# One-core-per-token-block hybrid attention layer: a front cut in halves, another order of all steps, 18 instead of 12 low parts by GpSimd, loads spaced behind the first tile

## The diff under test

`ORDER` is written anew from the first word to the last. The first two tiles (`HALVED = 2`) are normalized, transposed and split in halves of 512 columns, with words of their own for the second half (`XU`); the first weight chunk is split in halves as well, and its cut now stands behind the first tile's copies on ScalarE and VectorE. The spread norm_g is copied in halves. The dummy matmuls are 20 instead of 14, no longer in a row ahead of `GB` but strewn over the front. The sync engine issues the first weight chunk after GpSimd's first fills, and the loads behind it only when the first tile has landed. Of the 62 low parts 18 instead of 12 go to GpSimd, 44 instead of 50 to VectorE. The first `G` copy waits for the last weighing of the first branch's heads.

```diff
@@ -123,35 +123,35 @@
 
 
 ORDER = """
-F F F NM0 F F F F GB Wl SQ0 F Wh F GC XT0 F F NM1 SQ1 F Wl F VN7:0 F Wh XT1 VN7:1 SQ2 NM2 NM3 SQ3 E VN3:0 XT2 E VN3:1 SQ4 NM4
-    XT3 Wh E Wl VN4:0 NM5 SQ5 Wl Wh GW VN4:1 XT4 SQ6 E VN5:0 VN5:1 SQ7 NM6 NM7 XT5 Wl Wh Q0:0 Wl Wh VN6:0 E VN6:1 XT6 XT7 Wl Wh
-    Wl Wh Q0:1 E Kslc.0:0 E Kslc.0:1 QE0 Kslc.1:0 E Wh QT0 Kslc.1:1 Wl VT:0 VT:1
-S0 E VTT N0 Ck.0:0 X0 Ck.1:0 VTE
...
-S14 T13 L13 PV12 X14 N14 Z0:0 E Wh PV13 T14
-S15 Wl Wl Wh L14 N15 Wp V0.2:0 Z0:1 X15 Wh T15 PV14 L15 V0.2:1 QT1 E V0.3:0 Wh V0.3:1 E QE1 O13
-S16 E Z1:0 Wp Wh Wh Wp ZT0 Wl PV15 Wp Wh X16 N16 O15 Z1:1
-S17 T16 K2.0:0 E X17 L16 Wh K2.0:1 Wh PV16 N17 G0 ZT1 G1
-S18 E T17 K2.1:0 X18 L17 K2.1:1 N18 Wp Wl
-S19 L18 PV17 E T18 V1.0:0 Wh V1.0:1 X19 Wl Wh PV18 N19 Wl E
...
-S22 Wh T21 Wl PV20 X22 Wh BRnsa.0:0 L21 N22 Wl E O21 BRnsa.0:1 Wp Wh PV21 Wh T22 X23
-S23 Wl Wh Wp MG2:0 N23 Wh MG3:0 PV22 Wh Wh L22 Wh T23 MG2:1 MG3:1 Wl Wl PV23 Wl Wh Wh Wl E L23 E Wp BRdil.0:0 Wl Wp BRdil.1:0
-    O23 BRdil.0:1 Wh BRdil.1:1 G3 BRnsa.1:0 Wl Wh TB Wl Wh E Wh Wl E MT0 MT1 ME0 E BRnsa.1:1 Wp WO.1:0 Wh MT2 Wh ME1 Wl WO.0:0
-    MT3 Wl WO.1:1 ME2 Wh WO.0:1 Wl WO.0:2 ME3 WO.0:3 Wh Wl WO.1:2 Wh Wl WO.1:3 Wh Wl E E
+F F F GB F SQ0 F NM0 GC F F XT0 F F XU0 Wh F F F SQ1 VN7:0 F F Wl NM1 F F Wl Wh XT1 SQ2 NM2 XU1 F F F E SQ3 F NM3 VN7:1
+    VN3:0 XT2 E NM4 SQ4 VN3:1 XT3 VN4:0 VN4:1 Wh SQ5 Wl NM5 Wl Wh E GW XT4 SQ6 VN5:0 E NM6 VN5:1 SQ7 NM7 Wh XT5 Wl Wl Q0:0
+    VN6:0 VN6:1 Wh XT6 XT7 Q0:1 Kslc.0:0 E Kslc.0:1 Kslc.1:0 Wl Wh E E QE0 E QT0 Kslc.1:1 Wh VT:0 E VT:1 Wl
+S0 Wl Wh VTE VTT Ck.1:0 Wh N0 X0 E L0
...
+S14 L13 PV12 X14 Wh N14 E Z0:0 PV13 Wl T14
+S15 Wl N15 L14 Wh V0.2:0 Z0:1 L15 X15 E Wh Wp T15 Wh E PV14 V0.2:1 QT1 V0.3:0 QE1 O13 V0.3:1 E Wh
+S16 Wh Z1:0 Wh Wp Wp Wl Wp X16 ZT0 N16 PV15 Z1:1 G0 E Wh
+S17 T16 O15 X17 L16 K2.0:0 G1 K2.0:1 ZT1 N17 L17 PV16 Wh
+S18 Wh T17 K2.1:0 K2.1:1 E X18 N18 Wp
+S19 L18 E PV17 Wp T18 V1.0:0 X19 Wh Wp N19 V1.0:1 MG1:0 Wl E PV18 Wh
...
+S22 T21 PV20 X22 Wh BRnsa.0:0 L21 N22 BRnsa.0:1 O21 Wp Wp PV21 E
+S23 Wp T22 Wh MG2:0 X23 Wh Wh MG3:0 Wl N23 Wh Wh Wh L22 Wl PV22 T23 BRdil.1:0 MG3:1 Wl Wl Wl Wh PV23 MG2:1 Wh Wp
+    BRdil.0:0 BRdil.0:1 Wh BRdil.1:1 L23 Wl BRnsa.1:0 O23 Wp Wp E Wh G3 Wl Wp Wh Wh Wl E MT0 Wh E BRnsa.1:1 E ME0 Wh MT1 Wp
+    Wl Wh WO.1:0 WO.0:0 MT2 TB MT3 E WO.0:1 ME1 Wh WO.0:2 ME2 WO.1:1 Wp Wh Wl ME3 Wh Wh Wl Wl Wl WO.0:3 WO.1:2 E E WO.1:3
 """
@@ -170,6 +170,7 @@
 
 
 NBANK = 4
+HALVED = 2
 
 
 def make_banks():
@@ -387,6 +388,7 @@
         s_wgate, s_gh, s_gl, s_gmm, s_gexp, s_gsum, s_gate = (
             sem(n) for n in ("s_wgate", "s_gh", "s_gl", "s_gmm", "s_gexp", "s_gsum", "s_gate"))
         s_wh, s_wl, s_used, s_unit, s_eh = (sem(n) for n in ("s_wh", "s_wl", "s_used", "s_unit", "s_eh"))
+        s_wh_half, s_wl_half = sem("s_wh_half"), sem("s_wl_half")
         s_free = [sem(f"s_free{b}") for b in range(NBANK)]
         s_qt, s_qh, s_ql = (sem(n) for n in ("s_qt", "s_qh", "s_ql"))
         s_shift, s_gel, s_tanh, s_hid = sem("s_shift"), sem("s_gel"), sem("s_tanh"), sem("s_hid")
@@ -497,8 +499,20 @@
                         sp.wait_ge(*ended(LAST_TOKENS))
                     sp.dma_start(loaded(c), w_chunks[c].rearrange("p (i c) -> p i c", c=QUARTER)).then_inc(s_raw[RAW[c]], 16)
 
-                for word in LOADS:
+                def landed(word):
                     n = int(word[1:])
+                    if word[0] == "w":
+                        return s_raw[RAW[n]], 16 * RAW[:n + 1].count(RAW[n])
+                    return s_x[n % 3], 16 * (n // 3 + 1)
+
+                for j, word in enumerate(LOADS):
+                    n = int(word[1:])
+                    if j == 1:
+
+                        sp.wait_ge(s_pad, 1)
+                    if j == 2:
+
+                        sp.wait_ge(*landed(LOADS[0]))
                     if word[0] == "w":
                         load_chunk(n)
                         continue
@@ -579,7 +593,8 @@
 
                     if n == 0:
                         pe.wait_ge(s_ident, 2)
-                        pe.wait_ge(s_xn_half, 1)
+                    if n < HALVED:
+                        pe.wait_ge(s_xn_half, n + 1)
                     else:
                         pe.wait_ge(s_xn, n + 1)
                     if n == 1:
@@ -588,9 +603,9 @@
                     if n >= 2:
                         pe.wait_ge(s_xl, n - 1)
                     for k in range(KT):
-                        if n == 0 and k == KT // 2:
+                        if n < HALVED and k == KT // 2:
                             last.then_inc(s_turn_half, 1)
-                            pe.wait_ge(s_xn, 1)
+                            pe.wait_ge(s_xn, n + 1)
                         last = nc.tensor.transpose(ps[:, 2 + 2 * (n % 2) + k // 4, (k % 4) * P:(k % 4 + 1) * P],
                                                    xn[n % 2][:, k * P:(k + 1) * P], ident[:, :])
                     last.then_inc(s_turn, 1)
@@ -647,15 +662,21 @@
                                 last.then_inc(s_used, 1)
                     elif kind == "VN":
                         t = u[1]
-                        if t == OWN and part == 0:
-                            pe.wait_ge(s_xl_half, 1)
+                        n = TILE_ORDER.index(t)
+                        if n < HALVED and part == 0:
+                            pe.wait_ge(s_xl_half, n + 1)
                         else:
-                            pe.wait_ge(s_xl, TILE_ORDER.index(t) + 1)
+                            pe.wait_ge(s_xl, n + 1)
                         c = unit_chunk(u, part)
                         high, low = high_low(c)
-                        pe.wait_ge(*low_cut(c))
+                        if c == 0 and t == OWN:
+                            pe.wait_ge(s_wl_half, 1)
+                        else:
+                            pe.wait_ge(*low_cut(c))
                         rows = slice(t * P, (t + 1) * P)
                         for k in range(part * KT // 2, (part + 1) * KT // 2):
+                            if c == 0 and t == OWN and k == 2:
+                                pe.wait_ge(*low_cut(c))
                             cols = slice(k % 4 * 2 * P, (k % 4 + 1) * 2 * P)
                             last = three(ps[:, b, 0:2 * P], xh[:, k, rows], xl[:, k, rows], high[:, cols], low[:, cols], k == 0, k == KT - 1)
                     elif kind == "VT":
@@ -845,6 +866,10 @@
                     if SLOT_BEFORE[c] is not None:
                         act.wait_ge(*slot_free(c))
                     given, high, _ = cut_operands(c)
+                    if c == 0:
+                        nc.scalar.activation(high[:, 0:2, :], given[:, 0:2, :], ACT.Copy).then_inc(s_wh_half, 1)
+                        nc.scalar.activation(high[:, 2:4, :], given[:, 2:4, :], ACT.Copy).then_inc(s_wh, 1)
+                        return
                     nc.scalar.activation(high, given, ACT.Copy).then_inc(s_wh, 1)
 
                 def evict(u):
@@ -942,20 +967,25 @@
                         square_sum(step[1])
                     elif step[0] == "GC":
 
+                        act.wait_ge(s_xn_half, 1)
+                        nc.scalar.activation(norm_gb[:, 0:HALF], ps[:, 4, :], ACT.Copy)
                         act.wait_ge(s_xn, 1)
-                        nc.scalar.activation(norm_gb[:, :], ps[:, 4:6, :].rearrange("p b c -> p (b c)"), ACT.Copy).then_inc(s_const, 1)
+                        nc.scalar.activation(norm_gb[:, HALF:D], ps[:, 5, :], ACT.Copy).then_inc(s_const, 1)
                     elif step[0] == "XT":
                         n = step[1]
                         t, bank = TILE_ORDER[n], 2 + 2 * (n % 2)
-                        if n == 0:
-                            act.wait_ge(s_turn_half, 1)
-                            nc.scalar.activation(xh[:, 0:4, t * P:(t + 1) * P], ps[:, 2, :].rearrange("p (k t) -> p k t", t=P), ACT.Copy).then_inc(s_xh_half, 1)
-                            act.wait_ge(s_turn, 1)
-                            nc.scalar.activation(xh[:, 4:8, t * P:(t + 1) * P], ps[:, 3, :].rearrange("p (k t) -> p k t", t=P), ACT.Copy).then_inc(s_xh, 1)
+                        if n < HALVED:
+                            act.wait_ge(s_turn_half, n + 1)
+                            nc.scalar.activation(xh[:, 0:4, t * P:(t + 1) * P], ps[:, bank, :].rearrange("p (k t) -> p k t", t=P), ACT.Copy).then_inc(s_xh_half, 1)
                             continue
                         act.wait_ge(s_turn, n + 1)
                         nc.scalar.activation(xh[:, :, t * P:(t + 1) * P], ps[:, bank:bank + 2, :].rearrange("p b (k t) -> p (b k) t", t=P),
                                              ACT.Copy).then_inc(s_xh, 1)
+                    elif step[0] == "XU":
+                        n = step[1]
+                        t, bank = TILE_ORDER[n], 3 + 2 * (n % 2)
+                        act.wait_ge(s_turn, n + 1)
```

(70 more changed lines are left out.)

## What the kernel has to compute

```python
def hybrid_layer(xn, w_in, ...):                 # xn = rmsnorm(x), 1024 tokens x 1024
    proj = jnp.einsum('bsd,dc->bsc', xn, w_in)   # queries, keys, values, gates of both branches
    o_nsa = nsa_attention(...)                   # 8 heads: compressed, selected and window attention, gated
    o_nsa = o_nsa.reshape(B, S, NSA_WIDTH) * jax.nn.silu(z_n)
    o_dil = dilated_attention(...)               # 8 heads, three dilated windows merged by log-sum-exp
    o_dil = o_dil.reshape(B, S, DIL_WIDTH) * jax.nn.silu(z_d)
    mg = jax.nn.sigmoid(mg.reshape(B, S, 2, D_MODEL))
    merged = (mg[:, :, 0] * jnp.einsum('bsc,cd->bsd', o_nsa, w_br_nsa)
              + mg[:, :, 1] * jnp.einsum('bsc,cd->bsd', o_dil, w_br_dil))
    return jnp.einsum('bsd,de->bse', merged, w_out)

def reference(...):                              # DEPTH = 1
    h = x + hybrid_layer(rmsnorm(x, norm_g[0]), ...)
    return rmsnorm(h, final_g)
```

## Baseline

| what | value |
|---|---|
| time, median of 3 runs | 318.34 us (317.68 to 319.04) |
| the profiled execution's own time | 319.22 us |
| its span, slowest core (core 1) | 317.5 us |
| the other cores | 314.6 to 315.8 us |
| TensorE busy | 304.0 us, 96% |
| VectorE busy | 222.5 us, 70% |
| ScalarE busy | 204.5 us, 64% |
| GpSimd busy | 42.9 us, 14% |
| chain that ended last | TensorE 82%, VectorE 7%, ScalarE 5%, DMA 2% |
| TensorE busy in 10 to 15 us, granted clock | 2.51 of 5.00 us, 0.87 |
| TensorE busy in 15 to 20 us, granted clock | 4.20 of 5.00 us, 0.79 |
| TensorE busy in 50 to 250 us | 199.70 of 200.00 us |
| TensorE busy in 250 to 280, 280 to 300, 300 to 310 us | 28.87, 18.91, 9.71 us |
| TensorE busy in 310 to 318 us | 1.62 of 8.00 us |

### Profiler output for the unedited kernel

The page is one execution under the profiler, slowest core; times in us unless marked ns, Lnnn a source line. Parts: engine busy times, 40 slices in busy tenths (PEclk is TensorE's granted clock), DMA queues, the critical chain, the costliest instruction groups (busy, mean ns, idle before and its releaser), DMA issues.

```text
span 317.5 us, 4861 instructions; the slowest of 8 cores (314.6 to 317.5 us)
## 1 busy us (share of the span) xinstructions
PE 304.0 (96%) x1823; PEld 267.6 (84%) x1823; DVE 222.5 (70%) x408; ACT 204.5 (64%) x342; POOL 42.9 (14%) x40
## 2 busy tenths in 40 slices
PE   8689999999999999999999999999999999998992
PEld 6589988889988888887899999889999888786771
DVE  2769971648978877988688837656813556887994
ACT  3669865645554554947683674888644377897752
POOL 2020510000000001000000063330033100446400
PEclk9899999999999999999999999999999999999997
DMA  7838684200212240412413251522306306999901
GB/s 177 286 91 312 219 233 166 66 3 0 86 49 68 66 159 22 132 68 79 148 51 123 73 194 67 200 67 68 117 17 199 132 2 180 279 291 310 309 23 68
DMA packets 16361, 41.26 MB, mean 130 GB/s; under 512 B 1665, under 2 KB 7969, under 8 KB 16210
## 3 DMA queue, kind: packets, MB, share of 16 engines
q1 hardware_dynamic: 14832, 37.03, 36.9%
q0 software_dynamic: 1008, 2.83, 2.9%
q10 hardware_dynamic: 498, 1.09, 1.1%
HBM read 40.42 MB, written 0.52 MB: 129 GB/s over the span
## 4 chain that ended last, share of the span: by engine, by line
PE 82%; DVE 7%; ACT 5%; DMA 2%; issue 2%; SPq 0%; ACTq 0%; DVEq 0%
PE ps L574 20%; PE ps L576 20%; PE ps L575 20%; PE ps L783 6%; PE ps L752 6%; PE ps L740 3%; PE ps L739 3%; DMA raw<-in_w_chunks 2%; PE ps L594 2%; DVE wl L1036 1%; ACT ka L879 1%; DVE kb L1056 1%; PE ps L697 1%; DVE pt L1249 1%; ACT prob L994 0%
## 5 line engine op out<-in xcount | busy, mean ns | idle before, releaser
L574 PE MATMUL ps<-wh,xh 128*128 128x256 f32 (+1 forms) x224 | 71.1, 317 | 3.0 <-DVE xl L1189 2.1
L575 PE MATMUL ps<-wl,xh 128*128 128x256 f32 (+1 forms) x224 | 69.5, 310 | 0.0
L576 PE MATMUL ps<-wh,xl 128*128 128x256 f32 (+1 forms) x224 | 69.5, 310 | 0.0
L848 ACT ACTIVATE wh<-raw 128x1024 fp32r<-128x1024 f32 x48 | 49.8, 1055 | 17.2 <-PE ps L576 13.0
L574 PE MATMUL ps<-xh,wh 128*128 128x512 f32 (+2 forms) x136 | 52.5, 386 | 0.1
L576 PE MATMUL ps<-xh,wl 128*128 128x512 f32 (+2 forms) x136 | 51.4, 378 | 0.0
L575 PE MATMUL ps<-xl,wh 128*128 128x512 f32 (+2 forms) x136 | 51.3, 377 | 0.0
L1036 DVE TENSOR_TENSOR wl<-raw,wh 128x1024 fp32r<-128x1024 f32 x39 | 48.5, 1249 | 3.2 <-ACT wh L848 3.1
L574 PEld LDWEIGHTS ps<-wh,xh 128*128 128x128 f32 x224 | 42.8, 191 | 5.9 <-DVE xl L1189 2.3
L576 PEld LDWEIGHTS ps<-wh,xl 128*128 128x128 f32 x224 | 42.7, 191 | 2.3
L575 PEld LDWEIGHTS ps<-wl,xh 128*128 128x128 f32 x224 | 42.8, 191 | 1.8
(11 more groups left out here) (214 smaller groups left out, 481.4 us busy)
## 6 DMA issues: line engine op xcount, KB each, us to landing
raw<-in_w_chunks SPq DMA_DIRECT2D x50, 512.0 KB, 4.1
xt<-in_x SPq DMA_DIRECT2D x8, 512.0 KB, 6.2
over_h<-in_w_chunks SPq DMA_DIRECT2D x6, 512.0 KB, 6.7
over_l<-in_w_chunks SPq DMA_DIRECT2D x6, 512.0 KB, 7.3
w<-in_w POOLq DMA_DIRECT2D x1, 1024.0 KB, 10.5
table<-in_tab_slc POOLq DMA_DIRECT2D x1, 512.0 KB, 3.8
table<-in_tab_dil ACTq DMA_DIRECT2D x1, 512.0 KB, 4.0
x_own<-in_x POOLq DMA_DIRECT2D x1, 512.0 KB, 4.2
```

The costliest lines, as they stand in the source:

```text
L574: nc.tensor.matmul(dst, lh, rh, start=first, stop=False, skip_group_check=True)
L575: nc.tensor.matmul(dst, lh, rl, start=False, stop=False, skip_group_check=True)
L576: return nc.tensor.matmul(dst, ll, rh, start=False, stop=last, skip_group_check=True)
L848: nc.scalar.activation(high, given, ACT.Copy).then_inc(s_wh, 1)
```

## Timing with the edit

New time over old: 1.0216, so slower.

The changed kernel takes 325.02 us (median of 4 runs, 324.53 to 325.41) where the kernel before takes 318.19 (317.68 to 319.04): a ratio of 1.0216, 95% interval 1.0198 to 1.0233. It is slower by 6.8 us. In some executions the cores of one die ran at a lower granted clock and the kernel took 351 to 355 us; no time and no ratio in this document uses them.

What follows compares the result with a forecast made beforehand. The prediction took TensorE to bound the kernel: 318.3 - 2.5 (front) + 0.6 (front gain lost to busy VectorE, 30 to 40 us) - 0.8 (waits near the end) = 315.6 us, range 313.5 to 318.3.

Steps and rivals of the forecast that it cites:

- the 2.5 us in the front: Front: first projection 1.3 us earlier, then shorter steps for the second tile at a better clock another 1.2 us.
- the 0.8 us of waits near the end: Near the end: the new order may take away 0.8 of 2.2 us of TensorE waits (1.1, 0.6 and 0.5).
- six more low parts by GpSimd are neutral: Between 20 and 250 us TensorE hardly waits, so six low parts moved to GpSimd cannot give much.
- The first tile was to land about 1 us sooner: Front: later loads held back bring the first tile about 1 us sooner; the spread of norm_g takes half away.
- The first projection was to start 1.3 us sooner: Front: the first projection, starting at 12.26 us after 2.08 us of waiting, was put 1.3 us earlier.
- The second tile's products were to start 2.5 us sooner: Front: products starting at 19.25 us gain 1.3 us from the first projection and 1.2 from shorter steps and better clock.
- the strongest way to the slower side: Low clock lasts longer without dummies before norm_g's spread; late GpSimd low parts open 4 us waits: 320 us; slower 0.10.
- a step that the prediction counted as a gain: Front: first weights come well before 9.03 us, their cut no longer ahead of the tile's copies; no separate size.
- TensorE bounds the kernel: Whole kernel: TensorE is busy for 304.0 of 317.5 us and hardly waits between 20 and 250 us.

## Review

### Why the prediction was wrong

The prediction was 315.6 us, faster than the kernel before by 2.7; measured were 325.02 against 318.19. It went wrong in two terms of its sum, the 2.5 us in the front and the 0.8 us of waits near the end, and in what it took for granted about GpSimd.

**The main cause.** Near the end GpSimd's subtractions hold VectorE. A subtraction of 128x1024 floats takes GpSimd 2.4 us, and an instruction of VectorE with both operands in SBUF that starts meanwhile stands until it is over. Two additions of 64x128 took 3.42 us instead of 0.60 (0.84 in the kernel before, where they were briefly held too), two of 128x256 took 2.16 and 2.17 instead of 0.42, a low part 2.98 instead of 1.22. They lie between the last attention head and the output product, where TensorE has little else queued. TensorE waited 2.6 us for the first and 2.2 us for the others. Between these waits it ran 3.6 us at a granted clock of 0.53, which added nothing: in a run with four more dummies in front, four cores kept the full clock there, waited 2.6 us instead of 1.0 for the next held addition, and were no further. With the last six GpSimd subtractions cut down to 8 columns, the rest left out, the kernel took 319.0 us, with subtractions of full size that nobody waits for put back it took 325.6, and with fills of the same length in their place 318.9. So 6.0 of the 6.8 us come from these six instructions, and from what a subtraction does and a fill does not: it reads SBUF. The Trainium skill says the same in "SBUF — State Buffer", section "Who interferes with whom": a VectorE instruction with two SBUF inputs contends with a GpSimd instruction that reads SBUF, not with one that only writes it, and the ports that they share are an exclusive lock, so that the order of issue decides who blocks. The trace and these runs agree on each point.

**The step that six more low parts by GpSimd are neutral.** The prediction held that they could not give much, and took only their lateness for a danger (4 us of waits, 320 us). The danger was real, the way was another. When the last six low parts were made ready at once and GpSimd did subtractions for nobody behind them, none could be late, and the loss was all there. In the kernel before, one more low part on GpSimd, ready before TensorE had run out of other work, cost 2.7 us (321.06 us, ratio 1.0086, 1.0050 to 1.0122).

**The step that the waits near the end shrink by 0.8 us.** The prediction read three waits of 1.1, 0.6 and 0.5 us and hoped that a new order would remove some. The wait for the split attention output of the dilated branch grew from 1.1 to 2.6 us instead. The new order by itself saved little: with the order kept and the six subtractions small, that wait was gone, but others of 1.1 and 0.5 us stood near the end, on three cores a third of 0.4 to 0.8 us, and TensorE finished 0.1 us ahead of the kernel before.

**The step that the front gives 2.5 us.** It gave nothing: on the mean of eight cores TensorE was level with the kernel before at 47 us. The first tile was to land about 1 us sooner with the later loads held back; it came 0.18 us sooner (4.76 us, not 4.94). The first projection was to start 1.3 us sooner; it started 0.74 later (11.85, not 11.11). The second tile's products were to start 2.5 us sooner; they started 0.1 later (17.45, not 17.34), though the wait of 0.6 us ahead of them was gone. Two of the readings were those of one core: it had the latest start of the eight (12.26 us against a mean of 11.11), and the lower granted clock from 10 to 20 us (0.87 and 0.79) stood on that core alone, the other seven had 1.00, so there was little clock to win.

Two things ate what the halves saved. One is the clock of TensorE, which the change was to help: with three dummies instead of seven ahead of the spread of norm_g, its four matmuls took 3.70 us on the mean, not 2.66, the dummy matmuls between it and the first transposes started about 0.2 us apart on four cores, not 0.11, and the transposes, queued behind them, started at 8.55 us, not 7.68. With the four dummies put back they started at 7.69 and the first projection at 11.07 us, and TensorE was 0.9 us ahead of the kernel before at 47 us. That the dummies gone ahead of the spread would keep the clock low was named as part of the strongest way to the slower side, and that part held. The other is a step that the prediction counted as a gain: the cut of the first weight chunk no longer stands ahead of the tile's copies. On all eight cores the first projection then waited 1.15 us for the low part of these weights, ready at 11.71 us where it had been ready at 10.17, while the first half of the tile's low part was ready at 10.51 where it had been at 11.06. The weights had landed by 7.9 us on the mean in both kernels. No run put the cut back in front, so the 1.15 us are read from the wait and not from a time.

**What was right.** TensorE bounds the kernel, and the middle moves little: from 47 to 269 us the changed kernel never strays by more than 0.9 us from the one before.

**What stays open.** The small-piece run is still 0.25% over the kernel before. The three GpSimd subtractions between 266 and 276 us were left in place; VectorE's low part of the first half of the dilated branch's attention output took 2.06 us there instead of 0.43, TensorE waited 1.1 us for VectorE soon after, and it was 1.3 us behind at 289 us. No run took them out. In the run with the small pieces the same 1.3 us were there at 289 us and gone at 292, so they need not have reached the end. What the order of the end costs beside GpSimd's three subtractions of the kernel before was not measured.

### What to carry to other kernels

Before work goes from VectorE to GpSimd, look at what VectorE runs at that time: a two-operand instruction from SBUF stands until GpSimd's reading instruction ends, so an addition of 0.3 us on the critical chain became one of 2.35. Keep such work off the last serial chain. It is cheaper where TensorE has a long queue (5 us of held VectorE between 195 and 235 us left TensorE no later) or where VectorE's instructions have an operand in PSUM (0.41 us as ever). When a wait ends at a tile, ask what the next wait would be: the tile's halves were ready 0.55 us sooner than before, and the projection then stood for the weights. When judging a front or any stage of a program on eight cores, read the milestone on all cores: the slowest core of one run was over 1 us from the mean.

### What the runs showed of the hardware that was not expected

- A small shift decides who pays. GpSimd first by 0.15 us: VectorE's low part takes 3.31 us. VectorE first by 0.6 us: it takes 1.23 and GpSimd's 2.85 instead of 2.4.
- Two short additions in a row can be held by two GpSimd instructions in a row: the pair over `o_dil` took 1.03 and 2.35 us, where 0.3 us each is usual.
- Five fills of 128x512 in 2.87 us held none of VectorE's additions (0.60 and 0.42 us); one subtraction of 2.4 us held them all.
- A wait of 1.1 us of TensorE near the end left its clock alone (matmuls 0.23 us apart behind it). Around one of 2.5 or 2.6 us the granted clock fell to the lower of its two levels on all eight cores of the changed kernel, but on four of eight with four more dummies in front and on seven of eight with one more low part by GpSimd: a wait of that length does not always bring it.
- A lower clock of TensorE can be free. Where it fell, the next wait for VectorE was 1.0 to 1.3 us, where it did not it was 2.6 us, and both ended 7.0 us behind the start of the same matmul.
